# Rope tables of a hybrid encoder layer: eight half-size pieces in three stages over two buffer sets

### What does this kernel compute?

```python
def rope_partial(x):
    S = x.shape[1]
    half = ROT_DIM // 2
    inv = ROPE_THETA ** (-jnp.arange(half, dtype=jnp.float32) * 2.0 / ROT_DIM)
    ang = jnp.arange(S, dtype=jnp.float32)[:, None] * inv[None, :]
    cos = jnp.cos(ang)[:, None, :]
    sin = jnp.sin(ang)[:, None, :]
    ...
def encoder_layer(x, norm_pre, w_in, ...):
    h = rms_norm(x, norm_pre)
    z = h @ w_in
    ...
    q = rope_partial(q.reshape(B, S, N_HEADS, HEAD_DIM))
    k = rope_partial(k.reshape(B, S, N_HEADS, HEAD_DIM))
    ...
    attn = dilated_mixture_attention(q, k, v).reshape(B, S, D_ATTN) * jax.nn.silu(g_attn)
    conv = conformer_conv(c_a, c_b, ...) * jax.nn.silu(g_conv)
    y = jnp.concatenate([attn, conv], axis=-1) @ w_out
    return x + rms_norm(y, norm_post)
```

### Which lines change?

The pieces become 512 positions long, eight per job, and alternate between two sets of scratch rows. A piece is cut in three: `rope_a` (load and the six VectorE operations), `rope_b` (the two sines on ScalarE) and `rope_c` (the three VectorE operations that write the tables). A call of `rope_step` records c of piece r-2, b of piece r-1 and a of piece r; it is called in every second step of stage A, and the rest behind the last tile.

```diff
-            RPN = 1024
-            rp_pos, rp_s, rp_a = XR[:, 9216:9216 + RPN], ...
+            RPN = 512
+            rbase = 9216
+            rsets = [(XR[:, rbase + 3 * RPN * i:rbase + 3 * RPN * i + RPN], ..., ...) for i in range(2)]
...
-            def rope_piece(k):
+            def rope_a(k):
+                rp_pos, rp_s, rp_a = rsets[k % 2]
+                kp, ks, ka = ("posf", k % 2), ("s1", k % 2), ("ra", k % 2)
+                rp_si = rp_s.bitcast(I32)
                 c0 = RPN * k
...
+                P.dma(S, rp_pos, posd[job, c0:c0 + RPN].partition_broadcast(128), "r%d" % (k % 2), writes=[kp])
+                P.op(V, lambda e: e.tensor_scalar(out=rp_pos, in0=rp_pos, scalar1=invf, ...), reads=[kp, "prm"], writes=[kp])
+                P.op(V, lambda e: e.tensor_scalar(out=rp_s, in0=rp_pos, scalar1=1.0 / TWO_PI, ...), reads=[kp], writes=[ks, ka])
+                P.op(V, lambda e: e.tensor_copy(out=rp_si, in_=rp_s), reads=[ks], writes=[ks])
+                P.op(V, lambda e: e.tensor_copy(out=rp_s, in_=rp_si), reads=[ks], writes=[ks])
+                P.op(V, lambda e: e.scalar_tensor_tensor(out=rp_s, in0=rp_s, scalar=-TWO_PI, in1=rp_pos, ...), ...)
+                P.op(V, lambda e: e.tensor_scalar(out=rp_s, in0=rp_s, scalar1=-PIS, scalar2=PIS, op0=ALU.max, op1=ALU.min), ...)
+
+            def rope_b(k):
+                rp_pos, rp_s, rp_a = rsets[k % 2]
+                ks, ka = ("s1", k % 2), ("ra", k % 2)
+                P.op(A, lambda e: e.activation(out=rp_a, in_=rp_s, func=AF.Sin, scale=0.5), reads=[ks], writes=[ka])
+                P.op(A, lambda e: e.activation(out=rp_s, in_=rp_s, func=AF.Sin), reads=[ks], writes=[ks])
+
+            def rope_c(k):
...
+                P.op(V, lambda e: e.tensor_tensor(out=rp_a, in0=rp_a, in1=rp_a, op=ALU.mult), reads=[ka], writes=[ka])
+                P.op(V, lambda e: e.tensor_scalar(out=ropeC[:, c0:c0 + RPN], in0=rp_a, scalar1=-2.0, scalar2=1.0, ...), ...)
+                P.op(V, lambda e: e.tensor_scalar(out=ropeS[:, c0:c0 + RPN], in0=rp_s, scalar1=sgn, ...), ...)
+
+            NRP = NE // RPN
+            rstep = [0]
+
+            def rope_step():
+                r = rstep[0]
+                rstep[0] += 1
+                if 0 <= r - 2 < NRP:
+                    rope_c(r - 2)
+                if 0 <= r - 1 < NRP:
+                    rope_b(r - 1)
+                if r < NRP:
+                    rope_a(r)
...
-                    if rq and n_ % 4 == 2:
-                        rope_piece(rq.pop(0))
+                    if n_ % 2 == 1 and rstep[0] < NRP + 2:
+                        rope_step()
                     if t is None:
-                        while rq:
-                            rope_piece(rq.pop(0))
+                        while rstep[0] < NRP + 2:
+                            rope_step()
```

More of the change, by code:

```diff
@@ L330, in make_A @@
                     P.op(G, (lambda t: lambda e: e.memset(hT[:, :, t * 128:(t + 1) * 128], 0.0))(t), writes=[("hT", t)])
-            RPN = 1024
-            rp_pos, rp_s, rp_a = XR[:, 9216:9216 + RPN], XR[:, 9216 + RPN:9216 + 2 * RPN], XR[:, 9216 + 2 * RPN:9216 + 3 * RPN]
-            rp_si = rp_s.bitcast(I32)
+            RPN = 512
+            rbase = 9216
+            rsets = [(XR[:, rbase + 3 * RPN * i:rbase + 3 * RPN * i + RPN], XR[:, rbase + 3 * RPN * i + RPN:rbase + 3 * RPN * i + 2 * RPN],
+                      XR[:, rbase + 3 * RPN * i + 2 * RPN:rbase + 3 * RPN * i + 3 * RPN]) for i in range(2)]
@@ L334, in make_A @@
             halfpi = small[:, 9:10]
             P.op(G, lambda e: e.memset(halfpi, 0.5 * math.pi), writes=["small"])
-            def rope_piece(k):
+            def rope_a(k):
+                rp_pos, rp_s, rp_a = rsets[k % 2]
+                kp, ks, ka = ("posf", k % 2), ("s1", k % 2), ("ra", k % 2)
+                rp_si = rp_s.bitcast(I32)
                 c0 = RPN * k
[L339 to L343, removed]
-                P.op(V, lambda e: e.scalar_tensor_tensor(out=rp_s, in0=rp_s, scalar=-TWO_PI, in1=rp_pos, op0=ALU.mult, op1=ALU.add),
[L345 to L349, removed]
@@ new lines, in rope_a @@
+                P.dma(S, rp_pos, posd[job, c0:c0 + RPN].partition_broadcast(128), "r%d" % (k % 2), writes=[kp])
+                P.op(V, lambda e: e.tensor_scalar(out=rp_pos, in0=rp_pos, scalar1=invf, scalar2=None, op0=ALU.mult), reads=[kp, "prm"], writes=[kp])
+                P.op(V, lambda e: e.tensor_scalar(out=rp_s, in0=rp_pos, scalar1=1.0 / TWO_PI, scalar2=None, op0=ALU.mult), reads=[kp], writes=[ks, ka])
+                P.op(V, lambda e: e.tensor_copy(out=rp_si, in_=rp_s), reads=[ks], writes=[ks])
@@ new lines, in rope_a @@
+                P.op(V, lambda e: e.tensor_copy(out=rp_s, in_=rp_si), reads=[ks], writes=[ks])
+                P.op(V, lambda e: e.scalar_tensor_tensor(out=rp_s, in0=rp_s, scalar=-TWO_PI, in1=rp_pos, op0=ALU.mult, op1=ALU.add),
+                     reads=[ks, kp], writes=[ks])
+                P.op(V, lambda e: e.tensor_scalar(out=rp_s, in0=rp_s, scalar1=-PIS, scalar2=PIS, op0=ALU.max, op1=ALU.min), reads=[ks], writes=[ks])
+            def rope_b(k):
[3 more added lines that the diff above has]
+                P.op(A, lambda e: e.activation(out=rp_s, in_=rp_s, func=AF.Sin), reads=[ks], writes=[ks])
@@ L350, in rope_piece @@
+            def rope_c(k):
+                rp_pos, rp_s, rp_a = rsets[k % 2]
+                ks, ka = ("s1", k % 2), ("ra", k % 2)
+                c0 = RPN * k
+                P.op(V, lambda e: e.tensor_tensor(out=rp_a, in0=rp_a, in1=rp_a, op=ALU.mult), reads=[ka], writes=[ka])
                 P.op(V, lambda e: e.tensor_scalar(out=ropeC[:, c0:c0 + RPN], in0=rp_a, scalar1=-2.0, scalar2=1.0, op0=ALU.mult, op1=ALU.add),
-                     reads=["ra"], writes=["ropeC"])
+                     reads=[ka], writes=["ropeC"])
@@ L352, in rope_piece @@
                 P.op(V, lambda e: e.tensor_scalar(out=ropeS[:, c0:c0 + RPN], in0=rp_s, scalar1=sgn, scalar2=None, op0=ALU.mult),
-                     reads=["s1", "prm"], writes=["ropeS"])
-            rq = list(range(NE // RPN))
+                     reads=[ks, "prm"], writes=["ropeS"])
+            NRP = NE // RPN
[9 more added lines that the diff above has]
+                    rope_a(r)
```

### Where does the old version spend its time?

How to read it: one execution, slowest core, us unless ns; L and a number is a source line. 1 busy time by engine, 2 the same in 40 slices (tenths; PEclk the granted TensorE clock), 3 DMA queues, 4 the chain that set the end, 5 groups by cost and what they waited for, 6 DMA issues and landing times.

```text
span 3116.4 us, 41226 instructions; the slowest of 8 cores (3096.1 to 3116.4 us)
## 1 busy us (share of the span) xinstructions
PE 2214.1 (71%) x10916; PEld 984.8 (32%) x10916; DVE 1626.2 (52%) x2996; ACT 1323.2 (42%) x2472; POOL 47.4 (2%) x114
## 2 busy tenths in 40 slices
PE   1699776777664559977677767555897858585856
PEld 1344332323232224433232323222443424242322
DVE  5543545454455765364545555575624554555446
ACT  4424343535344443434353535444634444444343
POOL 0000000000000000000000000000000000000001
PEclk9899866565756879985757575687999757575759
DMA  5410100000104641000000010464300000000005
GB/s 143 137 51 1 28 1 28 1 28 1 31 11 133 204 141 57 1 27 1 28 1 28 1 41 1 143 202 134 95 14 24 4 25 4 24 5 28 14 31 193
DMA packets 55231, 160.98 MB, mean 52 GB/s; under 512 B 5472, under 2 KB 17888, under 8 KB 55008
## 3 DMA queue, kind: packets, MB, share of 16 engines
q1 hardware_dynamic: 48096, 133.18, 14.1%
q0 software_dynamic: 6912, 25.17, 2.1%
HBM read 133.16 MB, written 25.17 MB: 51 GB/s over the span
## 4 chain that ended last, share of the span: by engine, by line
PE 56%; DVE 21%; issue 11%; ACT 6%; DMA 5%; DVEq 1%; ACTq 0%; SPq 0%; POOLq 0%; POOL 0%
PE psall L261 20%; PE psall L538 10%; PE psall L724 6%; PE psall L763 6%; PE psall L752 5%; DVE s_XR L835 4%; PE psall L712 3%; DVE s_XR L833 2%; PE psall L395 2%; DVE s_SCR L718 2%; DVE s_XR L415 2%; DMA s_wst<-whp 1%; DVE s_SCR L736 1%; PE psall L579 1%; DMA y<-s_XR 1%
## 5 line engine op out<-in xcount | busy, mean ns | idle before, releaser
L261 PE MATMUL psall<-s_hT,s_wblk 128*128 128x512 bf16 (+1 forms) x3392 | 797.9, 393 | 32.5 <-POOL s_small L126 28.1
L734 ACT ACTIVATE s_SCR<-psall,s_vbt 128x256 bf16<-128x256 f32 (+1 forms) x828 | 459.8, 557 | 527.8 <-PE psall L712 481.5
L736 DVE TENSOR_TENSOR s_SCR<-s_SCR,s_cb 128x256 bf16<-128x256 bf16 (+1 forms) x828 | 283.9, 343 | 573.5 <-PE psall L712 306.7
L261 PEld LDWEIGHTS psall<-s_hT,s_wblk 128*128 128x128 bf16 x3392 | 336.4, 103 | 458.9 <-issue 148.4
L763 PE MATMUL psall<-s_SCR 128*128 128x128 bf16 x1152 | 237.4, 286 | 268.9 <-DVE s_XR L835 147.6
L724 PE MATMUL psall<-s_XR 64*128 64x128 bf16 (+1 forms) x1656 | 333.3, 394 | 19.9 <-ACT s_SCR L734 16.0
L538 PE MATMUL psall<-s_XR 128*128 128x512 bf16 x1488 | 326.3, 380 | 6.8 <-POOL s_small L126 6.8
L712 PE MATMUL psall<-s_cb,s_XR 128*128 128x128 bf16 x828 | 255.7, 309 | 3.0 <-ACT s_XR L676 2.8
L320 PE MATMUL psall<-s_cb,s_SCR 128*128 128x128 bf16 x640 | 62.5, 256 | 259.1 <-DVE s_SCR L308 246.2
L395 PE MATMUL psall<-s_wblk,s_catT 128*128 128x512 bf16 x768 | 194.3, 412 | 59.1 <-POOL s_small L126 33.2
L763 PEld LDWEIGHTS psall<-s_SCR 128*128 128x128 bf16 x1152 | 87.0, 105 | 431.5 <-issue 431.5
(11 more groups left out here) (93 smaller groups left out, 2149.0 us busy)
## 6 DMA issues: line engine op xcount, KB each, us to landing
s_SCR<-xw SPq DMA_DIRECT2D x80, 512.0 KB, 6.7
s_wst<-whp SPq DMA_DIRECT2D x48, 512.0 KB, 4.6
s_XR<-xw SPq DMA_DIRECT2D x48, 512.0 KB, 5.6
y<-s_XR POOLq DMA_DIRECT2D x48, 512.0 KB, 5.7
s_wst<-wcv SPq DMA_DIRECT2D x48, 384.0 KB, 4.4
s_wst<-wout SPq DMA_DIRECT2D x24, 512.0 KB, 4.2
s_XR<-pos SPq DMA_DIRECT2D x12, 512.0 KB, 9.2
s_XR<-gpost SPq DMA_DIRECT2D x3, 512.0 KB, 5.0
```

Of the source, the lines that this page charges most:

```text
L261: P.op(T, (lambda kc: lambda e: e.matmul(ps, lhsT=wblk[slot][:, kc, c0:c0 + 128], rhs=hT[:, kc, t0:t0 + n], start=(kc == 0), stop=(kc == 7 ...
L734: P.op(A, lambda e: e.activation(out=ptt[:, :, qa:qb], in_=psv[:, :, qa:qb], func=AF.Exp, bias=vbt[:, kti:kti + 1], scale=0.125), reads=[( ...
L736: P.op(V, lambda e: e.tensor_tensor(out=ptt[:, :, qa:qb], in0=ptt[:, :, qa:qb], in1=band_b[:, qa:qb].unsqueeze(1).to_broadcast([128, 2, qb ...
```

### How long did it take before?

| what | value |
| --- | --- |
| time, median of 2 runs | 3119.19 us (3117.09 to 3121.3) |
| the profiled execution: time, span of its slowest core | 3118.07 us, 3116.4 us |
| spans of the 8 cores | 3096.1 to 3116.4 us |
| busy share of the span: TensorE, VectorE, ScalarE | 71%, 52%, 42% |
| chain that ended last: TensorE, VectorE, issue, ScalarE | 56%, 21%, 11%, 6% |
| VectorE busy in 0 to 106 us (stage A, first job) | 58.90 us of 106 |
| VectorE busy in 1030 to 1083 us (E and A together) | 36.23 us of 53 |
| TensorE busy in 1030 to 1083 us | 24.34 us of 53 |

### Faster or slower?

Change in run time: -0.61%.

The changed kernel took 3101.98 us (median of 25 runs) where the kernel before, run beside it, took 3121.93 us (median of 24). Some runs of either kernel have the cores of one die at a lower granted clock and take some per cent longer; the ratio, 0.9939 with a 95% interval of 0.992 to 0.9957, leaves them out. That is 0.6% faster, some 19 us. The forecast was about 3116 us, a ratio of 0.999 to the 3119.19 us before, and lies above the interval. The profiled execution took 3093.37 us, its slowest core a span of 3091.8 us, with TensorE, VectorE and ScalarE busy for 72%, 53% and 44% of it.

The account below looks back on a forecast made before the run. VectorE and its ScalarE round trips were taken to pace stage A; -5 to -8 us in the first job and +4 us in E with A sum to -3 us, about 3116 us; slow side about 3127 us, a 4 us spread in the range.

Parts of the forecast that it names:

- The bound and the mechanism: In stage A, alone and between E's steps, in-order VectorE and its round trips to ScalarE set the pace, not TensorE.
- the 2.5 us idle time per piece: Stage A: VectorE idles 2.53 us while ScalarE loads the sine table and computes the first sine; twelve pieces make 30 us.
- The cost of the halves: Stage A: 512 columns take 0.42 or 0.69 us on VectorE; with gaps, some 1.8 us added per old piece.
- The step that failed: First job's stage A, without E: ScalarE has slack to reload, only 1.8 us paid per old piece; -5 to -8 us.
- smoother spacing: First job's stage A: more evenly spaced work fills other idle time, counted within the -5 to -8 us estimate.
- The smaller error: E with A: 3.1 us added per old piece for 2.5 us removed, +0.5 us each, +4 us over eight.
- four more reloads of the root's table per job: E with A: eight sine visits per job replace four, each reloading the root's table while VectorE waits; 1.28 us per old piece.
- The strongest way to the slow side: Reloads and doubled fixed costs fall on the path everywhere and the tail pieces delay stage C1; about 3127 us.
- The prediction's ceiling: Whole kernel: nothing can reach 2% (62 us), as the removable idle time is 30 us.

### Why was the prediction right about the mechanism and wrong about the size?

**The main cause of the 19 us.** VectorE runs its operations in order, and a piece recorded in one go made it wait for ScalarE's sine in the middle of the work. Recording the sine one call after its input, and its use one call later, took those waits away: on core 3, 10.4 us in the first job's stage A and 10.1 us in a mixed stage (E of one job with A of the next). With these waits went others that the inline piece had caused, for the square root of the tiles around it, 13.9 us in the first job's stage A on that core. With the stages alone, pieces at full size, the first job's stage A fell from 106.8 to 93.3 us and the mixed stages from some 160 to 151 us; halving alone made the kernel 1.8% slower. So the three-stage order earns the gain, and the halving spends part of it.

**The bound and the mechanism held.** The prediction said that VectorE and its round trips to ScalarE pace the stages, and that the 2.5 us idle time per piece would vanish. It did: after the change VectorE's operation on the sine has no wait. (The stages it called some 90 and some 150 us long measured 106.8 and some 160; no term of its sum hangs on that.) The cost of the halves held too: 427 and 692 ns measured against 0.42 and 0.69 us estimated. The Trainium skill, page "VectorE: DVE Perf Modes", section on the TRN2 errata, says that operations from SBUF pay a fixed extra cost per instruction, so that many small tiles pay it each time; the trace agrees (a halved operation takes 427 ns where half of 694 would be 347).

**The step that failed: the first job's stage A.** The prediction credited it with 5 to 8 us; it became 16 us shorter. Four sine waits of 2.53 us less 7.2 us for the halves (1.8 us on each of four pieces) make only 2.9 us; the rest, 2 to 5 us, was "smoother spacing", a term with no row behind it. What stood in its place is VectorE's wait for the square root of the tiles around a piece. On core 3 it fell from 14.3 to 0.4 us, which is more than the sine's 10.4. With the 1.4 us wait for a position load gone and the 7.2 us estimated for the halves the sum is -13.9 - 10.4 - 1.4 + 7.2 = -18.5 us, and core 3's stage went from 109.11 to 90.60 us, -18.5. On the other cores the wait for the root fell by 10.6 to 13.4 us and the stage by 12.2 to 17.8 us; the same sum, with the first tile's wait taken in, comes within 0.7 us of the measured change on each of the eight.

Of the 14.3 us on core 3, four waits of 1.16 us (4.6 us) each follow a reload of the root's table behind an inline sine, three of 1.70 to 2.35 us (6.1 us) stand at a tile that came late, and the rest are 0.4 to 0.9 us each. Both long kinds, behind one piece of the kernel before, core 3 (L305 is a tile's square, L307 the reciprocal of its root, L308 its scaling, L157 the issue of an input load):

```profile
50.19 1.04 ACT L305 ACTIVATE s_SCR<-s_SCR 128x1024 bf16<-128x1024 f32 x1
...
53.09 0.16 DVE L307 RECIPROCAL s_small<-s_small 128x1 f32<-128x1 f32 x1 [1.16 <-ACT s_small L306]
53.36 0.75 DVE L308 TENSOR_SCALAR s_SCR<-s_SCR,s_small 128x1024 bf16<-128x1024 f32 x1
...
54.19 0.33 SPq L157 DMA_DIRECT2D s_SCR<-xw  x1
...
59.34 1.06 ACT L305 ACTIVATE s_SCR<-s_SCR 128x1024 bf16<-128x1024 f32 x1 [2.44 <-PE psall L320]
...
60.98 0.16 DVE L307 RECIPROCAL s_small<-s_small 128x1 f32<-128x1 f32 x1 [2.35 <-ACT s_small L306]
```

The tile squared at 50.19, behind the two sines, is scaled by VectorE only at 53.36. That frees its input row (there are three, used in turn), and the load of the tile three later is issued at 54.19. The DMA view has it landed 5.0 us after its issue, at 59.2, and that tile's square starts at 59.34. The profile puts this wait down to transposes, but they had ended at 56.80. The DMA view from 40 to 66 us of the same core shows the gap (busy tenths of 40 slices):

```profile
DMA  6999898300000000000000049589989699889983
```

The transfers stand still for 15 slices, nearly 10 us. No run varies the number of input rows; that the late tile causes this wait is read from the times of this trace. With the stages alone, at full piece size, 9.2 us of waits for the root stay in that stage on core 3; with the halved pieces, called in every second step, 0.4 us. There, and only there, the halving pays for its added operations: 90.6 us with it, 93.3 without. On four of the eight cores this difference is 3.7 to 5.9 us, on the other four under 1.4.

**The smaller error: the mixed stages.** The prediction added 4 us over the two; they lost 3.5. Two terms were off. It charged four more reloads of the root's table per job at 1.28 us; the waits for E's root rose by only 3.8 us, three reloads, since the eighth pair of sines falls behind the last root. Table loads at E's root over the whole kernel, core 3, before and after (busy us, ns of one, idle time before it):

```profile
L412 ACT ACT_TABLE_LOAD x9 | 11.5, 1283 | 3.8 <-DVE s_small L411 3.8
```

```profile
L436 ACT ACT_TABLE_LOAD x15 | 19.2, 1283 | 59.2 <-DVE s_small L435 59.2
```

Six more over two mixed stages are three a stage. And the prediction missed waits for the output's sums of squares, which fell from 4.0 to 0.3 us in one mixed stage and from 2.0 to 0.3 in the other. They are 0.3 us with the stages alone and with the halving alone too, so neither is needed for it. What these runs share with the change is that the calls moved from steps 2, 6, 10 and 14 of stage A to odd steps; no run moved the step alone, so that this is the cause is not shown.

That a reload is on VectorE's path was right: with the table loaded early, by one extra square root behind each pair of sines, the mixed stages fell from 158.4 and 158.6 to 149.8 and 149.4 us and the kernel took 3079.32 us. The Trainium skill, page "ScalarE: Activation LUTs", section "Rules for kernel authors", advises to group functions by table set and to budget about 2.7 us for a switch. Here a switch shows 1.28 us, with the next operation starting 0.02 us behind it, and its place mattered more than its number: the kernel with the early root has as many pairs of sines as the change and more ScalarE work (223.08 us busy over the three stages of core 3, against 212.50), and is some 20 us faster.

**The strongest way to the slow side** was that reloads and fixed costs lie on the path everywhere and that the tail pieces delay C1. The reloads do lie on it in the mixed stages, but the first job's stage A hides them behind VectorE's work: an early table load left it at 91 us. The tail is part of the three stages, and all three became shorter. The prediction's ceiling, 30 us of removable idle time, counted the waits for the sine alone; the waits for the root in the first job's stage A and for the table loads in the mixed stages were not in it.

### What carries over to other kernels?

Where an in-order engine sends work to another and uses the answer at once, record the use a step later, before touching the size of the piece; halving alone only doubled the number of round trips here and cost 1.8%. When sizing such a change, add up every wait of the stalled engine near the piece and not only the one at the cut: the stall also delays the release of input rows and so the tiles behind it. If the helper engine switches tables, look at whether the load starts when somebody already waits for its result, and move it ahead with a dummy operation.

### What did the runs show of the hardware that was not expected?

A table load sits behind its own operation's wait: in a mixed stage of the changed kernel 1.28 us of load began only when VectorE's operand for the root was there (on core 2 the load at 1027.11, 0.08 us after that operand's operation ended), though ScalarE had been idle for 3.76 us. One square root of a single column behind the sines, 0.30 us long, was enough to bring the load forward: every wait for E's root is 0.56 us then, where it was 1.84 us behind a load.
